# Attention of a one-core transformer layer: masks and biases added by matmuls in PSUM, exponentials taken from PSUM, division in the turning matmul

## What was changed

A second constant, eight times the identity, is made at the start. The logit matmuls leave their PSUM groups open, and four or eight further matmuls of that constant with the mask or the bias add eight times either of them. VectorE takes only the maxima, from PSUM. ScalarE takes the exponentials from PSUM, with the scale of one eighth, and writes `probs`; then it builds eight diagonal matrices of the inverse row sums. TensorE turns the probabilities by a product with the diagonal matrix in the place of a transpose. Waits on VectorE's reading of the logits become waits on the exponentials. The `diag` tile shares space with routing, which brings waits on both sides.

```diff
+        diag_early = part(24576, 1024).rearrange("p (h k) -> p h k", h=HEADS)
+        diag_sample = part(32768, 1024).rearrange("p (h k) -> p h k", h=HEADS)
...
+            pool.wait_ge(S("ident_set"), 1)
+            pool.tensor_scalar(ident8[:, :], ident[:, :], 8.0, None, ALU.mult).then_inc(S("ident8_set"), 1)
...
                     act.wait_ge(to(L, "rowmax_ready"), br + 1)
+                    if br:
+                        act.wait_ge(to(L, "transposed"), batch(L, "prob", 0, PAIRS - 1) + 1)
                     for h in range(HEADS):
-                        act.activation(probs[:, h, 0:seen], probs[:, h, 0:seen], ACT.Exp, bias=rowmax[:, h:h + 1],
-                                       accum_out=rowsum[:, h:h + 1]).then_inc(to(L, "exp_done"), 1)
+                        act.activation(probs[:, h, 0:seen], logits[:, h, 0:seen], ACT.Exp, bias=rowmax[:, h:h + 1],
+                                       scale=HD ** -0.5, accum_out=rowsum[:, h:h + 1]).then_inc(to(L, "exp_done"), 1)
                     if L is A and br == 0:
                         yield at["centroids"]
                         copy_out(L, ("centroids",), [(cT[:, :, :], 0, 256)])
                     if L is not A and br == 0:
                         yield at["heads_b"]
                         heads_out(L, 1)
+                    yield at["soft_" + ab] + (3 if L is A else 2)
+                    act.wait_ge(to(L, "rowinv_ready"), br + 1)
+                    if L is B and br == 0:
+                        act.wait_ge(S("routed"), 3)
+                    elif L is C and br == 0:
+                        act.wait_ge(to(B, "branches_read"), 2)
+                    for h in range(HEADS):
+                        act.activation(L.diag[:, h, :], ident[:, :], ACT.Copy, scale=rowinv[:, h:h + 1]).then_inc(
+                            to(L, "diag_ready"), 1)
...
                     pe.wait_ge(to(L, "relu_done"), 1)
                 else:
-                    pe.wait_ge(to(L, "logits_read"), 1)
+                    pe.wait_ge(to(L, "exp_done"), HEADS)
...
                     for part, c0 in pair:
-                        if L is C:
-                            pe.matmul(widef[:, c0 + P:c0 + 2 * P], C.qT[br][part, hp, :], C.keys[br][part, hp, :],
-                                      start=True, stop=True)
-                        else:
-                            ins = pe.matmul(widef[:, c0:c0 + seen], L.qT[br][part, hp, :],
-                                            L.keys[br][part, hp, 0:seen], start=True, stop=True)
+                        out = widef[:, c0 + P:c0 + 2 * P] if L is C else widef[:, c0:c0 + seen]
+                        pe.matmul(out, L.qT[br][part, hp, :], L.keys[br][part, hp, 0:P if L is C else seen],
+                                  start=hp % 2 == 0, stop=False, skip_group_check=True)
                     for b in range(STREAMS if L is C else 0):
                         for part, c0 in pair:
                             ins = pe.matmul(widef[:, c0:c0 + P], qm[part, n % 2, b * P:b * P + P],
-                                            kcT[part, n % 2, b, :], start=b == 0, stop=b == STREAMS - 1)
+                                            kcT[part, n % 2, b, :], start=False, stop=False, skip_group_check=True)
                     if L is C:
                         ins.then_inc(to(C, "pair_scored"), 1)
-                if L is not C:
-                    ins.then_inc(to(L, "logits_done"), 1)
+
+                pe.wait_ge(S("ident8_set"), 1)
+                if br == 0:
+                    pe.wait_ge(to(L, "mask_ready"), 1)
+                elif L is A:
+                    pe.wait_ge(S("bias_masked"), 1)
+                elif L is C:
+                    pe.wait_ge(S("sample_bias_in"), 16 * HEADS)
+                    pe.wait_ge(S("own_bias_ready"), 1)
+                kinds = [[0], [1, 0], [1, 0]][L.tile]
+                for pair in range(4):
+                    two = logits[:, 2 * pair:2 * pair + 2, :]
+                    if br == 0:
+                        ins = pe.matmul(two[:, :, 0:seen], ident8[:, :],
+                                        mask[:, L.t:L.t + 1, 0:seen].to_broadcast([P, 2, seen]),
+                                        start=False, stop=True, skip_group_check=True)
+                        continue
+                    for k, kind in enumerate(kinds):
+                        ins = pe.matmul(two[:, :, k * P:k * P + P], ident8[:, :], bias[:, kind, 2 * pair:2 * pair + 2, :],
+                                        start=False, stop=True, skip_group_check=True)
+                ins.then_inc(to(L, "logits_done"), 1)
+
+            def prob_transposes(L, br, hp):
+
+                n, count, nk = batch(L, "prob", br, hp), len(L.trans), SEEN[L.tile] // P
+                pe.wait_ge(to(L, "transposes_copied"), n - count + 1)
+                for odd in range(2):
+                    h = odd * 4 + hp
+                    pe.wait_ge(to(L, "diag_ready"), HEADS * br + h + 1)
+                    for j in range(nk):
+                        c0 = (odd * nk + j) * P
+                        ins = pe.matmul(L.trans[n % count][:, c0:c0 + P], probs[:, h, j * P:j * P + P], L.diag[:, h, :],
+                                        start=True, stop=True)
+                ins.then_inc(to(L, "transposed"), 1)
...
-                pe.wait_ge(to(L, "probs_ready"), br + 1)
+                pe.wait_ge(to(L, "exp_done"), HEADS * (br + 1))
...
-                        transposes(L, ("prob", br, k), [probs[:, odd * 4 + k, j * P:j * P + P] for odd in range(2)
-                                                        for j in range(nk)])
+                        prob_transposes(L, br, k)
...
-                step(v.tensor_scalar(mask[:, L.t, 0:n], s, TAKEN / 2, NEG, ALU.is_gt, ALU.mult))
+                step(v.tensor_scalar(mask[:, L.t, 0:n], s, TAKEN / 2, NEG, ALU.is_gt, ALU.mult),
+                     name + "_mask_ready")
...
-                        yield at["soft_" + ab]
-                        v.wait_ge(to(C, "pair_scored"), (br + 1) * PAIRS)
-                    else:
-                        yield at["soft_" + ab]
-                        v.wait_ge(to(L, "logits_done"), br + 1)
-                    if br == 0:
-                        step(v.scalar_tensor_tensor(out=pr, in0=logits[:, :, 0:n], scalar=HD ** -0.5,
-                                                    in1=mask[:, L.t:L.t + 1, 0:n].to_broadcast([P, HEADS, n]),
-                                                    op0=ALU.mult, op1=ALU.add), name + "_logits_read")
-                    else:
-                        v.wait_ge(to(L, "transposed"), batch(L, "prob", 0, PAIRS - 1) + 1)
-                        if L is C:
-                            v.wait_ge(S("sample_bias_in"), 16 * HEADS)
-                        elif L is A:
-                            v.wait_ge(S("bias_in"), 16 * 4)
-
-                            step(v.memset(bias[0:CHUNK, 0, :, CHUNK:P], NEG), "bias_masked")
-                        kinds = [[0], [1, 0], [1, 0]][L.tile]
-                        for k, kind in enumerate(kinds):
-                            step(v.scalar_tensor_tensor(out=probs[:, :, k * P:k * P + P],
-                                                        in0=logits[:, :, k * P:k * P + P], scalar=HD ** -0.5,
-                                                        in1=bias[:, kind], op0=ALU.mult, op1=ALU.add),
-                                 name + "_logits_read" if k == len(kinds) - 1 else "dve_step")
-                    step(v.tensor_reduce(rowmax[:, :], pr, AX, ALU.max))
-                    step(v.tensor_scalar(rowmax[:, :], rowmax[:, :], -1.0, None, ALU.mult), name + "_rowmax_ready")
+                    yield at["soft_" + ab]
+                    v.wait_ge(to(L, "logits_done"), br + 1)
+                    step(v.tensor_reduce(rowmax[:, :], logits[:, :, 0:n], AX, ALU.max))
+                    step(v.tensor_scalar(rowmax[:, :], rowmax[:, :], -HD ** -0.5, None, ALU.mult),
+                         name + "_rowmax_ready")
+                    if L is A and br == 0:
+                        v.wait_ge(S("bias_in"), 16 * 4)
+                        step(v.memset(bias[0:CHUNK, 0, :, CHUNK:P], NEG), "bias_masked")
                     yield at["soft_" + ab] + (3 if L is A else 2)
                     v.wait_ge(to(L, "exp_done"), HEADS * (br + 1))
-                    step(v.reciprocal(rowinv[:, :], rowsum[:, :]))
-                    step(v.tensor_tensor(pr, pr, rowinv[:, :].unsqueeze(2).to_broadcast([P, HEADS, n]), ALU.mult),
-                         name + "_probs_ready")
+                    step(v.reciprocal(rowinv[:, :], rowsum[:, :]), name + "_rowinv_ready")
...
+                    elif t == 0 and q % 3 == 0:
+                        reader = B if q else A
+                        v.wait_ge(to(reader, "transposed"), batch(reader, "prob", 1, PAIRS - 1) + 1)
```

(24 more changed lines are left out.)

## The computation

```python
# branch a, for each query q and head h
logits = jnp.einsum('qhd,qkhd->qhk', qx, kg).astype(jnp.float32) * scale
logits = jnp.where(ok[:, None, :], logits, NEG)
p = jax.nn.softmax(logits, axis=-1)
out = jnp.einsum('qhk,qkhd->qhd', p, vg)
# branch b
s = jnp.einsum('cqhd,ckhd->chqk', qc, kb) * (HEAD_DIM ** -0.5)
s = jnp.where(ok[:, None, :, :], s + bias, NEG)
p = jax.nn.softmax(s, axis=-1)
o = jnp.einsum('chqk,ckhd->cqhd', p, vb)
# then
merged = ga * (oa @ w_br_a) + gb * (ob @ w_br_b)
x = x + merged @ w_out
ue = u[e]; ve = v[e]                       # gathered expert rows
a = gelu(einsum('nhkd,nd->nhk', ue, hx))
y = einsum('nhk,nhkd->nd', g * a, ve)
```

## Baseline

| what | value |
|---|---|
| median of 3 runs | 1325.99 us |
| span of the profiled execution | 1322.6 us |
| TensorE matmul busy | 1087.9 us (82%) |
| VectorE busy | 961.1 us (73%) |
| GpSimd busy | 651.1 us (49%) |
| ScalarE busy | 307.8 us (23%) |
| DMA | 460.63 MB, mean 348 GB/s |

### One profiled run, no edit

How to read it: one execution, slowest core, us unless ns; L and a number is a source line. 1 busy time by engine, 2 the same in 40 slices (tenths; PEclk the granted TensorE clock), 3 DMA queues, 4 the chain that set the end, 5 groups by cost and what they waited for, 6 DMA issues and landing times.

```text
span 1322.6 us, 12992 instructions
## 1 busy us (share of the span) xinstructions
PE 1087.9 (82%) x4321; PEld 728.7 (55%) x4321; DVE 961.1 (73%) x2083; ACT 307.8 (23%) x844; POOL 651.1 (49%) x570
## 2 busy tenths in 40 slices
PE   6988899896686668685667636699999999999997
PEld 3444683444243567342456625566666666666664
DVE  2731288898589798996888789988956566666666
ACT  2240222223211123120544648940000000000000
POOL 1210047466545665466664576566544444444443
PEclk9999899995798789878778856789999999999999
DMA  8996479869989999999998788789999999999998
GB/s 326 325 371 241 156 291 376 329 222 394 366 310 334 385 362 383 383 391 385 356 355 294 256 308 278 232 297 409 407 405 409 409 409 409 410 409 409 409 408 324
DMA packets 167347, 460.63 MB, mean 348 GB/s; under 512 B 14912, under 2 KB 36848, under 8 KB 167024
## 3 DMA queue, kind: packets, MB, share of 16 engines
q0 software_dynamic: 74784, 271.66, 54.4%
q1 hardware_dynamic: 92496, 188.14, 38.4%
HBM read 453.41 MB, written 6.34 MB: 348 GB/s over the span
## 4 chain that ended last, share of the span: by engine, by line
DMA 36%; PE 26%; DVE 20%; ACT 8%; POOL 5%; issue 5%; SPq 1%; DVEq 0%; ACTq 0%
DMA rows_ring<-in_peer_v,expert 17%; DMA rows_ring<-in_peer_u,expert 13%; DVE rows_ring L1735 8%; POOL rows_ring L706 4%; PE wide L1293 4%; PE accumA L1046 3%; PE accumB L1046 3%; DMA ring<-in_w_in 3%; DVE x L1740 3%; PE accumA L1067 2%; ACT hot L982 2%; DMA arena<-in_w_in 2%; ACT arena L739 1%; DMA bias_rows<-arena 1%; ACT hot L989 1%
## 5 line engine op out<-in xcount | busy, mean ns | idle before, releaser
L706 POOL DMA_INDIRECT rows_ring<-in_peer_u,expert x384 | 485.5, 1264 | 373.2 <-DVE dots L1735 272.1
L1735 DVE CUSTOM_DVE_ANT_0 rows_ring<-rows_ring,arena 128x1024 f32<-128x1024 f32 x384 | 458.7, 1223 | 90.6 <-DMA rows_ring<-in_peer_u,expert 87.6
L1345 PE MATMUL wide<-ring,arena 128*128 128x512 f32 x1024 | 440.1, 592 | 0.7 <-issue 0.7
L1345 PEld LDWEIGHTS wide<-ring,arena 128*128 128x128 f32 x1024 | 302.2, 295 | 138.1 <-issue 1.5
L1740 DVE SCALAR_TENSOR_TENSOR x<-rows_ring,dots,x 128x1024 f32<-128x1024 f32 x128 | 164.4, 1285 | 93.6 <-DMA rows_ring<-in_peer_v,expert 93.0
L706 POOL DMA_INDIRECT rows_ring<-in_peer_v,expert x128 | 122.2, 955 | 141.9 <-DVE x L1740 132.1
L1019 PE MATMUL transB<-ident,arena 128*128 128x128 f32 x165 | 31.4, 318 | 25.0 <-ACT arena L739 13.8
L1330 PE MATMUL transA<-arena,hot 128*128 128x128 f32 x128 | 24.7, 353 | 30.5 <-issue 28.8
L739 ACT ACTIVATE arena<-transB 128x512 f32<-128x512 f32 (+2 forms) x44 | 24.7, 564 | 101.9 <-PE transB L1019 99.5
L1330 PE MATMUL accumA<-arena,hot 128*128 128x128 f32 x128 | 23.4, 340 | 28.8 <-issue 27.1
L1019 PE MATMUL transA<-ident,arena 128*128 128x128 f32 x94 | 20.7, 353 | 31.2 <-DVE arena L1372 8.1
(11 more groups left out here) (303 smaller groups left out, 1434.7 us busy)
## 6 DMA issues: line engine op xcount, KB each, us to landing
ring<-in_peer_v SPq DMA_DIRECT2D x128, 512.0 KB, 6.8
arena<-in_w_in SPq DMA_DIRECT2D x15, 2048.0 KB, 15.9
ring<-in_w_in SPq DMA_DIRECT2D x9, 2048.0 KB, 16.8
arena<-in_w_pq SPq DMA_DIRECT2D x7, 2048.0 KB, 13.3
ring<-in_w_pq SPq DMA_DIRECT2D x5, 2048.0 KB, 15.7
arena<-in_w_out SPq DMA_DIRECT2D x4, 2048.0 KB, 10.6
arena<-in_w_br_a SPq DMA_DIRECT2D x3, 2048.0 KB, 16.6
ring<-in_w_br_b SPq DMA_DIRECT2D x3, 2048.0 KB, 9.1
```

The source lines that it names most:

```text
L706: pool.indirect_dma_start(rowbuf[:, n % ROWS, :], None, u_rows if n < U_ROWS else v_rows, index).then_inc(S(f"rows{n % ROWS}"), 16)
L1345: return pe.matmul(wide[:, 2 * t + half, :], dense[t][:, :, b], vblock[:, b % VBLOCKS, half * 512:half * 512 + 512], start=b == 0, stop=b ...
L1735: v.tensor_tensor_reduce(row, row, h2[:, t, :], 1.0, 0.0, ALU.mult, ALU.add, dots[:, t, k:k + 1]).then_inc(S("row_used"), 1)
```

## Measured

New time over old: 1.0047, so close to no change.

The changed kernel takes 1333.56 us (median of 13 runs, 1328.14 to 1337.65) against 1327.97 us of the kernel before (13 runs, 1314.75 to 1332.4): ratio 1.0047, 95% interval [1.0024, 1.007]. It is slower by about 6 us. Each ratio and its interval are taken over the fast runs of a kernel and of the kernel before beside it, and are not quotients of the medians.

What follows compares the result with a forecast made beforehand. It took TensorE to set the pace before the expert rows, then VectorE, row transfers and TensorE's second-tile attention chain. First tile +3.5, second +7, sample some 5 us back sum to +5.5: 1331 us, range 1318 to 1342.

Steps and rivals of the forecast that it cites:

- The total: Whole kernel: the sum of the per-tile effects is +5.5 us, giving 1331 us; slower had a chance of 0.55.
- its three terms: Per-tile effects: first tile +3.5 us, second tile +7 us, sample tile some 5 us coming back.
- VectorE would lose about 23 us of work: Scaling, masking and division leave VectorE, freeing about 9.2 us in each of second and sample tile, 4.9 in the first.
- a turn by a product streams twice as long as a transpose: Turning on TensorE: a true product counted at twice the transpose's streaming, some 0.4 to 1 us more for each four.
- First tile, +3.5 us: First tile, TensorE nearly full: 3.5 us of masks and 1.8 us of turning, less small waits, cost +3.5 us.
- Second tile, +7 us: Second tile: branch b's masks and four turns of branch a precede gate projection and weight transfer on the chain, +7 us.
- The wait that was to swallow VectorE's savings there: Second tile: VectorE's savings vanish into its own 15.9 us wait for the gate projection.
- Sample tile, some 5 of 9.2 freed us to come back: Sample tile: VectorE busy 143 of 160 us, DMA share 1.02, so some 5 of 9.2 freed us come back.
- The strongest way to faster: TensorE's additions disappear into weight waits, all wide VectorE savings count, about 14 us: about 1314 us; faster had 0.20.

## Afterwards

### Why the prediction was right, and which of its terms were not

The main cause of the measured 6 us is the work that moved to TensorE: 18.8 us of mask products and a turning by true products. With the mask products cut to two columns (9.8 of the 18.8 us stay) and the turning back at transposes, the changed kernel took 1327.4 us, level with before (ratio 1.0001 [0.9974, 1.0028], against 1.0047 [1.0024, 1.007] with them); the difference is 6.1 us, give or take 4.7. Each of the two cuts alone gave 1329.6 and 1330.0 us; the intervals don't tell those from the changed kernel, so the split between masks and turning stays open.

- The total, 1331 us by a sum of +5.5 us, was right: 1333.56 us, slower by 5.6 us than the 1327.97 us measured beside it. Two of its three terms were not, and their errors cancelled; that the sum came out so close is luck.
- That VectorE would lose about 23 us of work was right: 961.1 us fell to 938.4 us.
- That a turn by a product streams twice as long as a transpose was right. With a granted clock of 1.00 four transposes took 0.45 us before and four products (two records each) 0.91 us after:

```profile
487.08 0.45 PE transB L1019 x4
```

```profile
506.67 0.91 PE transB L1197 x8
```

  The Trainium skill (Perfetto Trace Analysis, Optimizing Tensor Performance, Transposes) says to use a transpose and not a standard matmul for a logical transpose. These two rows agree with it, 0.45 against 0.91 us. What the product did beside turning, the division, gave no time back on VectorE that the runs could show (last point but one).
- First tile, +3.5 us for masks and turning on a nearly full TensorE: the mechanism was right, the size too large. Its chain from the first gate projection to the branch-a product grew from 31.34 to 33.66 us, and was back at 31.52 us with the cuts made in this tile alone. That is 2.3 us. The masks of branch a (2.0 us) fell in part into a wait for weights, which shrank from 1.5 to 0.2 us; the chain also began 0.8 us later in this trace, and with 0.2 us behind it that makes the 3.3 us by which the first expert row was late.
- Second tile, +7 us for the masks of branch b and four turns of branch a: this step failed. VectorE came out of its wait for this tile's gate projection 3.9 us later (367.25 to 371.10 us), and 3.3 us of that it had brought along as the delay of the first expert row; the tile itself added 0.6 us (1.4 and 3.4 us in the traces of the other two kernels with both kinds of product in this tile). The products were there (3.65 us of masks on the chain), but TensorE's granted clock from 312 to 336 us was 1.00 and not 0.59, so that the projection behind them still ended at 336.6 us. I had priced the additions and held the clock at what it was. The step also took it that a later projection makes the weight transfer behind it later by as much. With VectorE's relief alone the projection ended 12.1 us earlier than before and that transfer landed 0.8 us earlier: most of its end was not set by the projection, in a stretch where the transfer engines were full (share 1.04).
- The wait that was to swallow VectorE's savings there did: it grew from 15.9 to 21.0 us, and the row that led by 1.6 us at its start (row 64) was 3.9 us late behind it (row 80). It was 21.4 us with VectorE's work put back too, so its growth is not the savings alone.
- Sample tile, some 5 of 9.2 freed us to come back: this step failed too. From row 80 to row 383 the delay grew from 3.9 to 6.8 us. VectorE did gain 3.4 us from row 112 to row 120; then a 512 KB values cache landed 13.2 us after its issue and not 6.8, TensorE waited 6.4 us for it, and VectorE's wait for TensorE's scores rose from 5.5 to 14.1 us. With VectorE's work put back and TensorE's left as changed, the values cache landed in 7.0 us, but TensorE then waited 11.8 us for a keys cache (7.0 before, none after), and VectorE waited 5.0 and 7.8 us for scores: the wait moved to another transfer. That kernel took 1335.5 us beside 1329.8 us before (ratio 1.003 [0.9997, 1.0062]): not shown slower than the changed kernel for 22.5 us more on VectorE, so that the relief was worth 3 us at most there. With the relief alone, and neither the full products nor diagonals, the kernel took 1326.8 us, ratio 0.999 [0.996, 1.0019].
- The strongest way to faster, 1314 us by the whole of the wide savings (a ratio of 0.991), thereby falls even for a version of this change in which VectorE gains and TensorE pays little.

What stays open: which transfer holds up which, in both tiles, and why between rows 208 and 264 the delay grows from 4.9 to 8.0 us. The change has nothing there. With both cuts made the delay stays between 0.4 and 1.7 us, but with VectorE's relief alone it grows too, by 2.5 us. No run was made for it.

### What to carry to other kernels

An engine that is busy for nine tenths of a stretch can still be worth little to relieve, if at each end it waits for a chain through another engine and its transfers: 22.7 us less work on VectorE gave at most a few us here. Look for the longest single wait behind the freed work, and then for what sets its end. If the chain ends in a transfer and all transfer engines are full (share 1.0 here), neither the freed work nor an earlier issue need move that end: a transfer issued 12.1 us earlier landed 0.8 us earlier. And where several transfers are under way, another pace can change which of them is late, so add up the waits for all of them before one is called the cause. Moving work to the engine that holds the chain costs time even so: 18.7 us more on TensorE made some 6 us.

### What the runs showed of the hardware

TensorE's clock in the second tile's chain of scores, turns and gate projection (about 300 to 340 us) went with whether TensorE had stood idle directly ahead of it. It had waited 4.58 us for VectorE in the kernel before, and 4.66 and 4.20 us in the kernels with mask products of two columns and with both cuts; there the chain ran at a mean granted clock of 0.57 to 0.59, most of it at the lower level (0.50, 1.2 GHz). It had waited 0 to 0.4 us in the changed kernel, with the cuts in the first tile alone, with VectorE's work put back and with the relief alone; there it ran at 1.00 (2.4 GHz). With the turning by transposes it ran at 1.00 until TensorE waited 1.95 us within the chain, and at 0.62 behind that. It is no rule for every wait: ahead of the first tile's gate projection 2.41 us (cuts in the first tile alone) went with a projection of 7.1 us, and 2.12 us (both cuts everywhere) with one of 8.8 us. The first instruction of the second tile's chain with the idle time ahead of it, in the kernel before and with the relief alone, and the window of the latter's chain:

```profile
305.33 1.12 PE L1019 MATMUL transA<-ident,arena 128*128 128x128 f32 x4 [4.58 <-DVE arena L1447]
```

```profile
300.61 0.66 PE L1028 MATMUL transA<-ident,arena 128*128 128x128 f32 x4 [0.36 <-DVE arena L1483]
```

```profile
300.60:324.60 24.00, 18.33 (x112) 11.43 (x112) 18.02 (x28) 5.55 (x10) 16.37 (x16) 1.00 1.04 398
```

The same four transposes took 1.12 us in the one and 0.66 us in the other. Why the wait is gone is only argued: in the changed kernel the mask products of branch a (3.7 us) stand ahead of it, and with the relief alone VectorE was ready 4.7 us earlier than before. From the start of branch b's scores to the end of the projection it was 27.6 us before (309.03 to 336.66), 24.8 us after (311.76 to 336.61) and 21.2 us with the relief alone (303.38 to 324.59). At full clock the full products thus cost 3.6 us more than two columns and transposes do, and the clock gave back at least 6.4 us.

The Trainium skill (TensorE: Matmul & The Clock Gate, Part 4: PE-mode transpose) says that a transpose doesn't count as busy for the clock in the way that a matmul does. The runs here do not separate that from the idle time: with transposes the chain ran at 0.57 behind a wait of 4.20 us and at 1.00 behind one of 0.36 us, and with turning products at 0.57 behind a wait of 4.66 us.
